# Decoder trunk on eight cores: where the first head's queries and keys are projected, and where the bias tables are made in the set-up

## What was changed

`FIRST` is put in the order query, key of block 0, query, key of block 1, and so on. `project` and `finish` become functions of the layer and the unit, outside the attention functions, with the same bodies; the first eight units use PSUM banks 0 to 3 in turn. TensorE runs the first units before the barrier: in the set-up after the twelve table matmuls, each pair waiting for its own four transposed tiles; in the output stage of layer 0 the first pair ahead of the gate matmuls of the last tile, the second after them, the other two at the end. ScalarE's copies move with them. In the set-up VectorE makes four tables ahead of each of the first three groups of rows (before: four between the second and third group, eight after the last), and normed tiles have eight buffers. GpSimd makes the low parts of the eight window tables within its loop over the groups, and so ahead of `second_loads`, which loads further weights.

```diff
...
+FIRST = [(nm, 0, i) for i in range(4) for nm in ("aq", "ak")]
 
...
-    s_h0 = [sem("dma_first_normed_transposed_%d" % i) for i in range(4)]
+    s_h0 = [sem("dma_first_normed_transposed_%d" % i) for i in range(8)]
...
-    hn0 += [b16(D_), b16(D_)]
+    hn0 += [b16(D_) for _ in range(6)]
...
     UPOS = {u: i for i, u in enumerate(ALLU)}
 
+    def unit_bank(u):
+
+        return UPOS[u] % 4 if UPOS[u] < 8 else 6 + UPOS[u] % 2
+
+    def unit_ahead(u):
+
+        pos = UPOS[u]
...
@@ -578,6 +587,9 @@
             if hd >= 2:
                 pe.wait_ge(s_bc.h, s_bc.at(hd - 2, "read"))
             pe.matmul(PS(6 + hd % 2)[:, 0:256], Jsb, Thk[:, hd, :], start=True, stop=True).then_inc(s_bm.h, s_bm.mark(hd))
+        pe.wait_ge(s_setv.h, s_setv.at("tv"))
+        for tb in range(4):
+            first_units(pe, 0, tb)
         stage_end(pe, "pe")
         for l in range(NL):
...
                 if t + 1 < NT:
                     p_tile(t + 1)
+                if l + 1 < NL and t >= NT - 2:
+                    if t == NT - 2:
+                        pe.wait_ge(s_t1.h, s_t1.at(l, NT - 1))
+                    first_units(pe, l + 1, t - (NT - 2))
+            if l + 1 < NL:
+                first_units(pe, l + 1, 2)
+                first_units(pe, l + 1, 3)
             stage_end(pe, "pe")
+
+    def project(pe, l, u):
+
+        pos = UPOS[u]
+        b = unit_bank(u)
+        kind = u[0]
+        if unit_ahead(u) is not None:
+            pe.wait_ge(s_ev.h, s_ev.at(l, unit_ahead(u)))
+        ring = ring_key(u)
+        if ring is not None and u[-1] == 0:
+            slot = RING.index(ring) % NRING
+            pe.wait_ge(s_wr[slot].h, s_wr[slot].at(l, ring))
+        if kind in ("aq", "ak", "ck", "cq"):
+            w = WR[RING.index(ring) % NRING]
+            tb = u[-1]
+            for kc in range(8):
+                mm = pe.matmul(PS(b), w[:, kc, :], hT[:, kc, tb * 512:(tb + 1) * 512], start=kc == 0, stop=kc == 7)
+        elif kind == "av":
...
+        mm.then_inc(s_pj.h, s_pj.mark(l, u))
+
+    def first_units(pe, l, tb):
+
+        for t in range(4 * tb, 4 * tb + 4):
+            if l == 0:
+                pe.wait_ge(s_h0[t % 8].h, s_h0[t % 8].at(t))
+            else:
+                pe.wait_ge(s_hT[t % 2].h, s_hT[t % 2].at(l, t))
+        for nm in ("aq", "ak"):
+            project(pe, l, (nm, 0, tb))
 
...
-        for u in FIRST:
-            project(u)
         for n in range(NSLOT):
             np_ = len(pieces(JOBS[n])) if n < NJ else 1
             for p in range(np_):
...
+
+
+    def finish(act, l, u):
+
+        kind = u[0]
+        b = unit_bank(u)
+        act.wait_ge(s_pj.h, s_pj.at(l, u))
+        if u in TPOS and TPOS[u] >= 2:
+            act.wait_ge(s_post.h, s_post.at(l, tmp_before(u)))
+        if u in TPOS:
+            ta, tb_ = TR[TPOS[u] % 2]
...
+        ins.then_inc(s_ev.h, s_ev.mark(l, u))
+
+    def first_finished(act, l, tb):
+        for nm in ("aq", "ak"):
+            finish(act, l, (nm, 0, tb))
 
...
         act.wait_ge(s_lm.h, s_lm.at(l, "dots"))
         act.activation(out=stat[:, 38:40], in_=stat[:, 36:38], func=AF.Exp).then_inc(s_le.h, s_le.mark(l))
         for n in range(NSLOT):
             if n <= NJ:
                 for u in units_before(n):
-                    finish(u)
+                    finish(act, l, u)
             if n < NJ:
                 probs(n)
             for j in DUE.get(n - 2, []):
...
+            first_finished(act, 0, tb)
         stage_end(act, "act")
         for l in range(NL):
...
                     cast(t + 2)
                 if l + 1 < NL:
+                    if t == NT - 1:
+                        first_finished(act, l + 1, 0)
                     act.wait_ge(s_pf.h, s_pf.at(l, t))
                     if t > 0:
                         act.wait_ge(s_xq.h, s_xq.at(l, t - 1))
                     if t >= 2:
                         act.wait_ge(s_vr.h, s_vr.at(l, t - 1))
                     act.activation(out=yj[2], in_=xt[t % 6], func=AF.Square, accum_out=stat[:, 2 + t % 2:3 + t % 2]).then_inc(s_xq.h, s_xq.mark(l, t))
+            if l + 1 < NL:
+                for tb in range(1, 4):
+                    first_finished(act, l + 1, tb)
             stage_end(act, "act")
 
...
         for g in range(4):
-            if g == 2:
-                for hd in range(4):
+            if g < 3:
+                for hd in range(4 * g, 4 * g + 4):
                     tables(hd)
             if g == 0:
                 dve.wait_ge(s_row.h, s_row.at("gpre0"))
             dve.wait_ge(s_r0.h, s_r0.at(g))
             for t in range(4 * g, 4 * g + 4):
-                if t >= 4:
-                    dve.wait_ge(s_h0[t % 4].h, s_h0[t % 4].at(t - 4))
-                dve.scalar_tensor_tensor(out=hn0[t % 4], in0=xall[t], scalar=stat[:, 16 + t:17 + t], in1=gpre0,
+                if t >= 8:
+                    dve.wait_ge(s_h0[t % 8].h, s_h0[t % 8].at(t - 8))
+                dve.scalar_tensor_tensor(out=hn0[t % 8], in0=xall[t], scalar=stat[:, 16 + t:17 + t], in1=gpre0,
                                          op0=ALU.mult, op1=ALU.mult).then_inc(s_hn.h, s_hn.mark(0, t))
-        for hd in range(4, 12):
-            tables(hd)
         dve.tensor_copy(out=maskB, in_=maskAC[:, 0, 128:256])
         stage_end(dve, "dve")
...
@@ -1542,11 +1576,12 @@
             if g == 1:
                 ring_load(pool, 0, 0)
                 ring_load(pool, 0, 1)
+            if g in (1, 2):
+                for hd in range(4 * g, 4 * g + 4):
+                    pool.wait_ge(s_bc.h, s_bc.at(hd, "hi"))
+                    pool.tensor_tensor(out=bC0[:, 1, hd - 4, :], in0=tb0[hd % 2], in1=bC0[:, 0, hd - 4, :], op=ALU.subtract
+                                       ).then_inc(s_bl.h, s_bl.mark(hd))
         second_loads(pool, 0)
-        for hd in range(4, 12):
-            pool.wait_ge(s_bc.h, s_bc.at(hd, "hi"))
-            pool.tensor_tensor(out=bC0[:, 1, hd - 4, :], in0=tb0[hd % 2], in1=bC0[:, 0, hd - 4, :], op=ALU.subtract
-                               ).then_inc(s_bl.h, s_bl.mark(hd))
         stage_end(pool, "pool")
         for l in range(NL):
             pool_attention(pool, l)
...
+            sp.dma_start_transpose(out=hT[:, :, t * 128:(t + 1) * 128], in_=hn0[t % 8]).then_inc(s_h0[t % 8].h, s_h0[t % 8].mark(t, by=16))
         sp.wait_ge(s_bl.h, s_bl.at(11))
         sp.dma_start(out=bc_d.ap(), in_=bC0.rearrange("p a b c -> p (a b c)")).then_inc(s_bcd.h, s_bcd.mark(by=16))
...
```

More of the change, by code:

```diff
@@ L94 @@
 }
-FIRST = [("aq", 0, i) for i in range(4)] + [("ak", 0, i) for i in range(4)]
+FIRST = [(nm, 0, i) for i in range(4) for nm in ("aq", "ak")]
 def spread():
@@ L538, in emit @@
     UPOS = {u: i for i, u in enumerate(ALLU)}
+    def unit_bank(u):
+        return UPOS[u] % 4 if UPOS[u] < 8 else 6 + UPOS[u] % 2
+    def unit_ahead(u):
+        pos = UPOS[u]
+        return ALLU[pos - 4] if 4 <= pos < 8 else ALLU[pos - 2] if pos >= 10 else None
     TMPU = [u for u in ALLU if u[0] in ("az", "bz", "cz", "lat", "kv", "bq")]
@@ L647, in pe_program @@
                     p_tile(t + 1)
-            stage_end(pe, "pe")
+                if l + 1 < NL and t >= NT - 2:
[5 more added lines that the diff above has]
+                first_units(pe, l + 1, 3)
+            stage_end(pe, "pe")
+    def project(pe, l, u):
[14 more added lines that the diff above has]
+        elif kind == "av":
+            t = u[1]
+            if t == 0:
+                pe.wait_ge(s_wv.h, s_wv.at(l))
+            for kc in range(8):
+                mm = pe.matmul(PS(b), hT[:, kc, t * 128:(t + 1) * 128], Wv[:, kc, :], start=kc == 0, stop=kc == 7)
+        elif kind in ("az", "bz", "cz"):
+            if u[2] == 0:
+                pe.wait_ge(s_wz.h, s_wz.at(l, u[:2]))
+            for t2 in range(2):
+                t = 2 * u[2] + t2
+                for kc in range(8):
+                    mm = pe.matmul(PS(b)[:, t2 * 256:(t2 + 1) * 256], hT[:, kc, t * 128:(t + 1) * 128], Wz[:, kc, :],
+                                   start=kc == 0, stop=kc == 7)
+        elif kind == "lat":
+            t = u[1]
+            if t == 0:
+                pe.wait_ge(s_wl.h, s_wl.at(l))
+            for kc in range(8):
+                mm = pe.matmul(PS(b)[:, 0:416], hT[:, kc, t * 128:(t + 1) * 128], Wlat[:, kc, :], start=kc == 0, stop=kc == 7)
+        elif kind == "kv":
+            for t4 in range(4):
+                t = 4 * u[1] + t4
+                for kc in range(8):
+                    mm = pe.matmul(PS(b)[:, t4 * 128:(t4 + 1) * 128], hT[:, kc, t * 128:(t + 1) * 128], Wlat[:, kc, 256:384],
+                                   start=kc == 0, stop=kc == 7)
+        elif kind == "bq":
+            if u[1] == 0 and u[2] == 0:
+                pe.wait_ge(s_wu.h, s_wu.at(l))
+                for t in range(12, 16):
+                    pe.wait_ge(s_lT[t % 4].h, s_lT[t % 4].at(l, t))
+            for t4 in range(4):
+                t = 4 * u[2] + t4
+                for kc in range(2):
```

(92 more changed lines are left out.)

## What the kernel has to compute

```python
for l in range(DEPTH):                      # DEPTH 2, D_MODEL 1024, SEQ 2048
    h = rms_norm(x, norm_pre[l])
    u = h @ w_in[l]
    (a_q, a_k, a_v, a_z, b_q, b_kv, b_kr, b_z,
     c_q, c_k, c_v, c_z, g) = jnp.split(u, split_points, axis=-1)
    ...
    oa = diff_attention(a_q, a_k, a_v, lam, rel_bias)            # scores + bias[bucket(i - j)]
    ob = mla_attention(q_nope, q_rope, k_nope, k_rope, v_m)
    oc = sliding_window_attention(c_q, c_k, c_v, sinks, rel_bias)
    gates = jax.nn.sigmoid(g).reshape(B, S, N_BRANCHES, D_MODEL)
    y = (gates[:, :, 0] * ((oa * jax.nn.silu(a_z)) @ w_br_a[l])
         + gates[:, :, 1] * ((ob * jax.nn.silu(b_z)) @ w_br_b[l])
         + gates[:, :, 2] * ((oc * jax.nn.silu(c_z)) @ w_br_c[l]))
    x = x + rms_norm(y @ w_out[l], norm_post[l])
    x = x + jax.nn.sigmoid(x @ w_ple_gate[l]) * (p[l] @ w_ple_proj[l])
```

## Baseline

| | |
|---|---|
| median of 3 runs | 2601.25 us (2600.83 to 2602.19) |
| the profiled execution | 2601.65 us, span of its slowest core 2600.0 us |
| spans of the 8 cores | 2583.9 to 2600.0 us |
| granted TensorE clock, mean by core | 0.919 to 0.928 |
| busy: TensorE, VectorE, ScalarE, GpSimd | 83%, 52%, 52%, 42% |
| chain that ended last: TensorE, issue, VectorE, DMA queue of SyncE | 59%, 9%, 8%, 7% |
| matmuls of the projections with 512 columns (L670) | x832, 198.6 us busy, mean 385 ns |

### Its profile

The page is one execution under the profiler, slowest core; times in us unless marked ns, Lnnn a source line. Parts: engine busy times, 40 slices in busy tenths (PEclk is TensorE's granted clock), DMA queues, the critical chain, the costliest instruction groups (busy, mean ns, idle before and its releaser), DMA issues.

```text
span 2600.0 us, 50788 instructions; the slowest of 8 cores (2583.9 to 2600.0 us)
## 1 busy us (share of the span) xinstructions
PE 2160.3 (83%) x15114; PEld 1136.1 (44%) x15114; DVE 1343.9 (52%) x3010; ACT 1349.4 (52%) x2942; POOL 1084.2 (42%) x1930
## 2 busy tenths in 40 slices
PE   1499998777769879998868999886777897999898
PEld 0244545544455334443323555554545532444343
DVE  3245766677754632223562566666777455222265
ACT  3156776677766622223434667666777664222243
POOL 3124635644353025543660546455524401455343
PEclk9999998879789989999989999987979898999999
DMA  8738878789988945643964677867998797377154
GB/s 215 108 72 116 145 121 133 132 149 165 169 128 115 166 77 59 79 57 104 187 156 70 101 135 123 142 129 142 156 170 155 117 152 124 33 82 86 49 142 143
DMA packets 970948, 318.52 MB, mean 123 GB/s; under 512 B 925580, under 2 KB 954680, under 8 KB 970296
## 3 DMA queue, kind: packets, MB, share of 16 engines
q1 hardware_dynamic: 828432, 264.52, 53.6%
q0 software_dynamic: 140672, 49.16, 17.7%
q10 hardware_dynamic: 1576, 1.59, 0.3%
HBM read 137.81 MB, written 25.18 MB: 63 GB/s over the span
## 4 chain that ended last, share of the span: by engine, by line
PE 59%; issue 9%; DVE 8%; SPq 7%; DMA 6%; POOL 6%; ACT 4%; DVEq 0%; POOLq 0%; ACTq 0%
PE ps L596 13%; PE ps L670 6%; PE ps L603 6%; PE ps L760 6%; DMA arena<-arena 5%; SPq L1618 5%; PE ps L683 4%; DVE arena L1072 4%; PE ps L791 4%; PE ps L642 3%; PE ps L615 3%; PE ps L764 3%; PE ps L676 2%; PE ps L739 2%; PE ps L690 2%
## 5 line engine op out<-in xcount | busy, mean ns | idle before, releaser
L1072 DVE TENSOR_SCALAR_CACHE_REDUCE arena<-ps 128x1024 f32<-128x1024 f32 (+7 forms) x512 | 498.0, 989 | 407.3 <-PE ps L764 216.1
L760 PE MATMUL ps<-arena 96*128 96x512 bf16 (+7 forms) x1280 | 384.5, 376 | 125.5 <-DVE arena L1072 116.0
L596 PE MATMUL ps<-arena 128*128 128x512 bf16 x1536 | 366.2, 382 | 14.7 <-SPq L568 14.7
L924 ACT ACTIVATE arena<-arena 128x1152 bf16<-128x1152 f32 (+15 forms) x256 | 306.3, 1197 | 125.5 <-DMA arena<-arena 74.6
L918 ACT ACTIVATE arena<-arena 128x1152 bf16<-128x1152 f32 (+15 forms) x256 | 306.0, 1197 | 89.8 <-DVE arena L1072 87.9
L1251 DVE SCALAR_TENSOR_TENSOR arena<-arena,ps 128x512 f32<-128x512 f32 x192 | 132.1, 688 | 384.6 <-ACT arena L975 381.5
L975 ACT ACTIVATE arena<-ps 128x512 f32<-128x512 f32 x192 | 114.6, 597 | 415.4 <-PE ps L603 415.4
L1072 DVE TENSOR_SCALAR_CACHE_REDUCE arena<-ps,arena 128x128 f32<-128x128 f32 (+7 forms) x256 | 208.2, 817 | 136.4 <-PE ps L764 66.2
L1400 POOL TENSOR_TENSOR arena<-arena 128x512 f32<-128x512 f32 x96 | 121.8, 1269 | 322.5 <-ACT arena L863 322.4
L596 PEld LDWEIGHTS ps<-arena 128*128 128x128 bf16 x1536 | 150.8, 98 | 197.9 <-issue 18.7
L683 PE MATMUL ps<-arena 128*128 128x256 bf16 x1536 | 196.9, 285 | 43.1 <-DMA arena<-w_in 21.6
(11 more groups left out here) (186 smaller groups left out, 3566.6 us busy)
## 6 DMA issues: line engine op xcount, KB each, us to landing
arena<-w_in POOLq DMA_DIRECT2D x68, 256.0 KB, 5.7
arena<-x SPq DMA_DIRECT2D x32, 512.0 KB, 9.0
arena<-arena SPq DMA_TRANSPOSE x716, 3.8
x_scr<-arena SPq DMA_DIRECT2D x16, 512.0 KB, 3.4
arena<-x_scr SPq DMA_DIRECT2D x16, 512.0 KB, 5.2
out<-arena SPq DMA_DIRECT2D x16, 512.0 KB, 3.6
u_scr<-arena SPq DMA_DIRECT2D x14, 512.0 KB, 3.4
arena<-u_scr SPq DMA_DIRECT2D x14, 512.0 KB, 5.5
```

The costliest lines, as they stand in the source:

```text
L596: pe.matmul(PS(pg), WG[wb][:, kc, br, :], hT[:, kc, tb * 512:(tb + 1) * 512], start=kc == 0, stop=kc == 7)
L760: mm = pe.matmul(ps[:, 0:b - a], q, kr[hd % 2][p0:p0 + K, a:b], start=True, stop=True)
L924: act.activation(out=PB[slot4(n)][:, 0:N], in_=SB[s_slots(n)[0]][:, 0:N], func=AF.Exp, scale=-1.0, bias=mn[:, 4 * (n % 4) + last:4 * (n % ...
L1072: dve.tensor_scalar(out=buf[:, c0:c0 + w], in0=PSP((pair + 2 * p) % 4)[:, 0:w], scalar1=0.0, scalar2=start, op0=ALU.add, op1=ALU.min, accu ...
```

## A guess before measuring

It took TensorE's near-idle waits before two barriers, and the eight projections all other engines wait out after each, as the cost: 2601.2 - 6 (layer 1) - 10 (set-up) = about 2585; predicted 2586 us, range 2576 to 2597.

## On the chip

Change in run time: -0.44%.

The kernel with the change took 2595.23 us, that of before 2603.06 us in the same session (medians of 14 runs each). The ratio is 0.9956, with a 95% interval of 0.9936 to 0.9976: faster by 6 to 17 us, 11.5 us in the middle. A quantity that scatters less than the slowest core is the mean span of a core: 2593.2 us before (14 runs, those beside the experiments among them) and 2585.1 us after (9 runs), each with a standard error of 0.7 to 0.8 us, so 8.1 us less.

A forecast was written before the change was run, and what follows sets the result against it.

The forecast's parts named there:

- the set-up's term of 10: Set-up: projections moved ahead of the barrier let the first scores start at 107.5 to 109 us, 10 us earlier.
- the term of 6 for layer 1: End of layer 0's output stage: projections ahead of the barrier let layer 1's scores start at 1376.3 us, 6 us earlier.
- Third group of norms at 74 to 79 us, fourth at 81 to 86: Set-up, VectorE: tables 7.4 us, norms 4.9 a group and eight more tables 8.7 give these times for the norms.
- The last transposition at 100 us: Set-up: large weight loads, moved from 64 to about 81 us, fall on the last transpositions; the last was put at 100.
- Scores before the change at 118.91: Set-up of the kernel before: the first scores come at 118.91 us, the base from which the 10 us were counted.
- 1376.3 - 1365.1 = 11.2 us: Before layer 1: last 16 matmuls 5.5 us after the transposition, copy and barrier 1.2, scores at 1376.3 us.
- delay the chain by 3.5 us: Output stage of layer 0: the first two projections, 16 matmuls ahead of tile 15's gate matmuls, make the chain 3.5 us later.
- No give-back behind the two places: Attention behind both places is unchanged and keeps TensorE busy, so no give-back was expected beyond a little clock.
- The other side, 2608 us: Weight loads and late norms hold the last transpositions until 115 us, layer 1 loses 3.5 us: 2608 us; slower had chance 0.04.
- the forecast had counted 5.5 us for it: Before layer 1: the last 16 matmuls follow the transposition, partly at half clock after idle time, and take 5.5 us.

## Review

### Why the prediction was right in direction and range, and wrong in one of its two terms

**The outcome and its main cause.** The change saved 7.8 us by the medians, 2603.06 to 2595.23 (11.5 us by the ratio of 0.9956, 8.1 us by the mean span of a core), and all of it comes from the end of layer 0's output stage. There 48 of the 64 matmuls that project head 0's queries and keys now run before the last normed tile is there, most of them in time in which TensorE waited; the last 16 alone remain behind its transposition. From the last tile's `wpp` matmuls to layer 1's first scores it took 38.4 us before and 29.7 us after, on the mean of the cores. With this part alone the mean span of a core was 2585.3 us against 2593.2 before and 2585.1 with both parts; with the set-up's part alone it was 2594.7, no gain.

**The time, 2586 us with a range of 2576 to 2597, faster with a chance of 0.89.** It came out faster, at 2595.23 us, inside the range near its upper end. The forecast of 16 us less was too much against 7.8 to 11.5: the set-up's term of 10 was missing altogether, and the term of 6 for layer 1 came out at 8.7. That the time still lies in the range is owed to the range's width and to that second error, which made up for part of the first.

**The step that failed: the set-up gives 10 us, scores at 107.5 to 109.** They came at 116.2 us on the mean of the cores, 117.24 on the slowest. The reasoning named every part (tables first, norms later, weight loads on top of the last transpositions). It put the last transposition at 100 us, 14 us behind the last norms that were to end at 86. It landed at 110.4, 16.3 us behind norms that ended at 94.1: of the 10.4 us, 8.1 were the norms and 2.3 the transpositions. The base was misread as well:

- *Third group of norms at 74 to 79 us, fourth at 81 to 86.* Measured at 79.92 to 85.15 and at 89.27 to 94.1. On this core TensorE's table matmuls began at 50.33, not at 47.41, and the eight window tables took 11.0 us between the groups of norms, not 8.7; for 2.92 us of that VectorE waited for GpSimd's low part of an earlier table. GpSimd's row scales of the fourth group follow its low parts and began only at 80.57. Their first four steps then took 1.02 to 1.07 us each, while VectorE was normalizing the third group; in the kernel before, with VectorE at its short table steps, the same four took 0.19 to 0.35 us. The Trainium skill, page "SBUF — State Buffer", section "Who interferes with whom", says that a VectorE instruction with two inputs in SBUF contends with a GpSimd instruction that reads SBUF. By that rule the norms, whose tile and row both lie in SBUF, hold GpSimd up; the trace agrees, with about 1.05 us beside them and 0.20 us from the moment they end.
- *The last transposition at 100 us.* It landed at 110.4 on the slowest core. The loads are issued behind those scales, at 89.33 and not at 81, and still fall on the last four transpositions, whose median was 11.0 us. With the loads issued at 40 us and nothing else changed, the four took 3.3 us, the last pair of units started at 97.79 us, the scores came at 103.5 on the mean, and the kernel took 2583.01 us, 12 us less again. The norms were as late there (89.06 us). So the loads beside the last transpositions kept the scores at 116.2 us: without them the new set-up has its scores 10.9 us earlier than the old one (114.4 to 103.5). How much of that early loads would give the old set-up too was not run. The Trainium skill, page "DMA: Bandwidth & Descriptors", section "Issuing engines are not separate DMA queues", says that DMAs started by different engines run on the same 16 DMA engines and interleave. The trace agrees: transpositions from SyncE's queue went from 3.3 to 11.0 us when GpSimd's loads ran beside them.
- *Scores before the change at 118.91.* That is the latest of eight cores; they lie between 112.3 and 118.9 with a mean of 114.4. A saving in the mean that is counted from the latest core is 4.5 us too large before any mechanism comes in.

**Layer 1, 6 us earlier.** Right in mechanism, 8.7 us in size. The part behind the last norm was put at 1376.3 - 1365.1 = 11.2 us, and 11.2 us was measured (before 21.6). The part ahead of it was wrong: the first pair, put in front of the last tile's gates, was to delay the chain by 3.5 us. It delayed the gates by 5.1 us, since it took 5.30 us where 3.62 had been assumed, but the last norm by only 1.7 us on the mean (16.9 to 18.5 us behind the tile's `wpp` matmuls). Before the change GpSimd was still working on tile 14's scale when tile 15's square was ready, so about 3 us of the delay hit no one. With the pair moved behind the gates the norm came 1.4 us earlier and the scores 0.9 us earlier, on six cores of one execution.

**No give-back behind the two places.** Right: the attention, merge and output stages kept their lengths within the scatter of the cores (layer 1's attention 813.2 us before and 814.0 after, the last stage 146.8 and 147.1; layer 0's attention 814.3 and 816.6, where single cores scatter by 2 to 4 us).

**The other side, 2608 us.** It named the right danger, transpositions under the loads, and put them at 115 us; they landed at 110.4 on the slowest core and took the whole gain of the set-up, but left that of layer 1.

### What to carry to other kernels

Work moved ahead of a barrier gains only as much as its last input comes early, so follow that input alone: its producer's queue, and the transfers issued beside it. When code is reordered on an engine that also issues loads, ask at what time those loads now start and on whose transfers they fall; moving three loads from 89 to 40 us was worth 12 us on top of the change here, more than the change itself. Read a stage's start on all cores before counting a saving from it, and look whether the engine next on the chain was free at all before charging it with a delay.

### What the runs showed of the hardware

A transposition of one 128x1024 bf16 tile by DMA took 3.1 to 3.3 us from issue to landing with no weight load beside it, and up to 13.5 us with three weight loads beside it (the set-up's transpositions of the kernel after, line 1764):

```profile
DMA to landing us min/median/max: 3.1/3.3/13.5
```

TensorE's granted clock in the set-up of the change, by stretch (the last three columns are granted clock, DMA share and GB/s; 0.50 is the lower of the clock's two levels, 1.2 GHz, and 1.00 is 2.4 GHz):

```profile
60.00:75.00 15.00, 5.85 (x11) 2.93 (x12) 13.08 (x20) 0.00 (x0) 7.91 (x13) 0.50 0.66 124
75.00:90.00 15.00, 9.45 (x36) 3.89 (x37) 7.39 (x9) 2.39 (x4) 10.92 (x26) 0.84 0.46 86
90.00:112.00 22.00, 6.95 (x19) 2.33 (x18) 4.28 (x5) 1.19 (x2) 2.05 (x3) 0.58 1.09 180
```

Each of the pairs that waited for its tiles began at the lower level: the 16 matmuls after an idle time of 15.05 us took 5.85 us, the 16 after 5.50 us took 6.27 us, where sixteen at the upper level took 3.62 us. The granted clock was 0.50 in their first microseconds (110.4 to 114 and 89.1 to 93.5 us). The exposed pair, at 5.85 us, thus took 2.2 us more than at the upper level; the forecast had counted 5.5 us for it. Before the change all 64 took 15.90 us, 1.4 us more than 64 at that pace (14.48).
